# Hybrid decoder layer on eight cores: Exp's table loaded between query evictions, bank waits ahead of the value projection, an earlier first cast and more products of zeros

## The chip, the cores and the metric

The kernel runs on the 8 cores of one Trainium2 chip. Each core computes one batch element (4096 tokens of 1024 channels) by itself; the cores share nothing but the memory. The metric is the device time in microseconds of the slowest core, the median over runs.

## What is computed

The reference, cut to what matters (8 query heads and 2 key and value heads of 64, window and block 128):

```python
xn = rms_norm(h, mix_norm)
q, k, v, cb, cc, cx, ga, gc = split(xn @ w_in + b_in)
attn = sliding_window_attention(q, k, v, sinks)      # softmax with a sink in the sum
conv = cb * causal_depthwise_conv(cc * cx, conv_w)
h = h + (sigmoid(ga) * (attn @ w_attn_branch) + sigmoid(gc) * (conv @ w_conv_branch)) @ w_out
hn = rms_norm(h, ffn_norm)
gate, val = split(causal_depthwise_conv(hn @ w_up, ffn_conv_w))
h = h + (silu(gate) * val) @ w_down
return rms_norm(h, final_norm)
```

## The kernel before

The sequence is worked off in 8 tiles of 512 tokens (t = 0 to 7, L = 7), each of 4 blocks of 128 rows (s or c). First the mixer (attention and convolution) runs over all tiles, then the feed-forward part runs over all of them; between the two, h and its normed rows hn go through DRAM. All weights of a part lie in SBUF as bf16. They are cast from float32 by DMAs that GpSimd (POOL) issues: `load_mixer(n)` (L981) for the 19 loads of the mixer, all in tile 0, `load_up` and `load_down` for the feed-forward part, from tile 7 on.

Each engine has a program written out by hand, with semaphores between them. The order of a mixer tile on TensorE (PE): four query projections and K's (`project`, L382), the value projection in four groups of eight 128-column products (L528), the scores of block 0 (`scores`, L401), then for each block c: the projections cx, cc, cb (L382), attention times value (`pv`, L424), the scores of block c + 1. After the blocks come the gates: ga and gc of channel groups 0 and 1 (items 18, 19, 21, 22), the two branch products per channel group (L563, L569) with the other gates between them, and at last the output projection (`wout`, L442), 64 products. In tiles 0 and 7 (`turned`) PE transposes the attention rows itself (`turn_attn`, L434); in the others a DMA that SyncE (SP) issues does it. The normed rows of x of tiles 1 to 7 are transposed by DMA into nT (L1157).

The eight PSUM banks go round in the order of `psum_order`: the n-th use of a bank waits, in `bank_free(key)`, until the use eight places earlier has been read out. `scores_ready(t, qb)` gathers the waits ahead of a block's scores: for block 0 that Q and K are evicted (qk_done) and that the last tile's K and V were kept (kvh_done), then the banks of the four scores and of cx. For block 0 it is called at s == 3 in the value projection, for the others ahead of `pv`.

ScalarE (ACT) evicts Q (L694) and K (L699) by Identity, takes Exp of the scores (L651), evicts cx (L708), copies turned rows (`turned_rows`, L657) and takes the sigmoids of the gates (L724); it also takes the squares of rows for the norms (L615). Its functions need tables; a load (ACT_TABLE_LOAD) is put in automatically in front of the first function that the current table lacks. VectorE (DVE) adds the value's bias (L890), masks the exponentials (L810), then runs per block the convolution: CX = cc * cx (L901), three taps (L908, L913), convT (L919), and the attention's normalisation (L781, L786, L797), and the mask of the next block.

The start: SP loads the first four blocks of x, ACT squares them, POOL computes the root (`root`, L999, L1007), DVE (blocks 0, 1; L873) and ACT (blocks 2, 3; L630) scale them, PE transposes them (`turn_x0`, L486), DVE writes them to nT (`x0_turned`, L855), and PE projects the queries by halves (`project_half`, L495). Between these PE multiplies zeros (`warm(n)`, L474: n products of 512 columns into a bank that is not in use).

Of the kernel before, what the change touches and what calls it, by code (L numbers as in the profile page):

```python
# [7 lines left out]
F32 = mybir.dt.float32  # L8
BF16 = mybir.dt.bfloat16
AF = mybir.ActivationFunctionType  # L10
# [54 lines left out]
def psum_order(ntiles):  # L65

    order = [("nx", 0, s) for s in range(NSUB)]
    for t in range(ntiles):
        order.extend([("q", t, g) for g in range(4)])
        order.extend([("k", t), ("v", t)])  # L70

        def scores(qb):
            for pc in ([1] if (t == 0 and qb == 0) else [0, 1]):
                for kv in range(2):
                    order.append(("sc", t, qb, pc, kv))
        scores(0)
        turned = t == 0 or t == ntiles - 1
        for c in range(4):
            order.extend([("cx", t, c), ("cc", t, c)])
            if turned and c > 0:  # L80
                order.append(("at", t, c - 1))
            order.extend([("cb", t, c), ("p0", t, c), ("p1", t, c)])
            if c < 3:
                scores(c + 1)
        order.extend([("ga", t, 0), ("gc", t, 0)])
        if turned:
            order.append(("at", t, 3))
        order.extend([("ga", t, 1), ("gc", t, 1), ("ab", t, 0), ("vb", t, 0), ("ab", t, 1), ("vb", t, 1)])
        for c in range(2, 8):
            order.extend([("ga", t, c), ("gc", t, c), ("ab", t, c), ("vb", t, c)])  # L90
        for s in range(NSUB):
            order.extend([("wo", t, s, 0), ("wo", t, s, 1)])
    for t in range(ntiles):
        for j in range(22):
            order.extend([("up", t, 2 * j), ("up", t, 2 * j + 1)])
        for s in range(NSUB):
            order.extend([("dd", t, s, 0), ("dd", t, s, 1)])
    order.append(("dd", ntiles - 1, 3, 2))
    return {key: u for u, key in enumerate(order)}, order
# [14 lines left out]
def build_nc(ntiles):  # L114
# [15 lines left out]
    with ExitStack() as ctx:  # L130
# [5 lines left out]
        def sb(name, shape, dt):  # L136
            n = 4 if dt == F32 else 2
            for k in shape[1:]:
                n *= k
            here = place[0]  # L140
            place[0] += (n + 31) // 32 * 32
            return at(name, shape, dt, here)

        def newsem(name):
            return ctx.enter_context(nc.semaphore(name))
# [10 lines left out]
        sk = sb("sk", [128, 8], F32)  # L156
        den = sb("den", [128, 8], F32)
        rcp = sb("rcp", [128, 8], F32)
        mhalf = sb("mhalf", [128, 1], F32)
        ones64 = sb("ones64", [128, 64], BF16)  # L160
        W = sb("W", [128, NSLOT, 1024], BF16)
# [48 lines left out]
        bank_full = [newsem("bank_full%d" % b) for b in range(8)]  # L210

        sk_done = newsem("sk_done")
        sq_done = newsem("sq_done")
        x0a_done = newsem("x0a_done")
        qk_done = newsem("qk_done")
# [90 lines left out]
        def turned(t):  # L306

            return t == 0 or t == L
# [60 lines left out]
        def tensor_program(pe):  # L369
# [14 lines left out]

            def scores_ready(t, qb):

                if qb == 0:
                    pe.wait_ge(qk_done, 5 * t + 5)
                    if t > 0:
                        pe.wait_ge(kvh_done, 2 * t - 1)  # L390
                for pc in ([1] if (t == 0 and qb == 0) else [0, 1]):
                    for kv in range(2):
                        bank_free(pe, ("sc", t, qb, pc, kv))
                bank_free(pe, ("cx", t, qb))
# [75 lines left out]
            def warm(n):  # L470

                b = USE[("q", 0, 3)] % 8
                for _ in range(n):
                    pe.matmul(ps[0:64, b * 512:(b + 1) * 512], ones64[:, :], PT[0][:, 0:512], start=True, stop=True)  # L474
# [23 lines left out]
                    ins.then_inc(full(key)[0], 1)  # L498

            turn_x0(0)  # L500
            warm(2)
            turn_x0(1)
            warm(3)
            pe.wait_ge(nT0_done, 2)
            project_half(0, 0)
            turn_x0(2)
# [7 lines left out]
            for t in range(ntiles):  # L514
# [6 lines left out]
                key = ("v", t)  # L521
                b = USE[key] % 8
                bank_free(pe, key)
                for s in range(NSUB):
                    if s == 3:
                        scores_ready(t, 0)
                    for kc in range(8):
                        ins = pe.matmul(ps[:, b * 512 + s * 128:b * 512 + (s + 1) * 128], nT[:, kc, s * 128:(s + 1) * 128],  # L528
                                        ap[:, kc * 128:(kc + 1) * 128], start=kc == 0, stop=kc == 7)
# [13 lines left out]
                        scores(t, c + 1)  # L543
                project(t, 18)
                project(t, 19)
                if turned(t):
                    turn_attn(t, 3)
                project(t, 21)
                project(t, 22)
                for c in range(8):  # L550
                    it = 18 + 3 * c
# [57 lines left out]
        def scalar_program(act):  # L609
# [78 lines left out]
            for t in range(ntiles):  # L688
                for g in range(4):
                    key = ("q", t, g)  # L690
                    act.wait_ge(*full(key))
                    if t > 0:
                        act.wait_ge(*full(("sc", t - 1, 3, 1, 1)))
                    act.activation(out=QT[:, g, :], in_=bank(key), func=AF.Identity, bias=cc(C_BIAS + ITEMS[g][2]),  # L694
                                   scale=1.0).then_inc(qk_done, 1)
                act.wait_ge(*full(("k", t)))
                if t > 0:
                    act.wait_ge(kvh_done, 2 * t - 1)
# [13 lines left out]
                    if c < 3:  # L712
                        scores(t, c + 1)
                for c in range(8):
                    if turned(t) and c == 1:
                        turned_rows(t, 3)
                    if c < 3:
                        act.wait_ge(convT_done, 4 * t + 4)
                    else:
                        act.wait_ge(mg_done, 8 * t + c - 2)  # L720
                    for i, kind in enumerate(("ga", "gc")):
                        key = (kind, t, c)
                        act.wait_ge(*full(key))
                        act.activation(out=tmp[(2 * c + i) % 6][:], in_=bank(key), func=AF.Sigmoid,  # L724
                                       bias=cc(C_BIAS + ITEMS[18 + 3 * c + i][2]), scale=1.0).then_inc(sig_done, 1)
                    if 0 < t < L and 1 <= c <= 4:
                        x_square(t + 1, c - 1)
                if t == 0:
# [40 lines left out]
        def vector_program(dve):  # L769
# [99 lines left out]
            for s in range(NSUB):  # L869
                if s < 2:  # L870
                    dve.wait_ge(rs_done, n_row("x", 0, s))
                    dve.wait_ge(x_in[s], 16)
                    dve.tensor_scalar(out=xsb[s][:], in0=X[:, s, :], scalar1=rs[:, s:s + 1], scalar2=0.0,  # L873
                                      op0=ALU.mult, op1=ALU.add).then_inc(x0v_done, 1)
                else:
                    x0_turned(s - 2)
            x0_turned(2)
            x0_turned(3)
            dve.wait_ge(cst_in, 16)
            dve.wait_ge(cbf_in, 16)  # L880
            for t in range(ntiles):
# [95 lines left out]
        def gpsimd_program(pool):  # L977
# [50 lines left out]
            pool.memset(Vt[:, :, :, 64:66], 1.0).then_inc(set_done, 1)  # L1028
            pool.wait_ge(set_done, 4)
            pool.memset(PT[0][:, 0:512], 0.0).then_inc(zero_done, 1)  # L1030
            root("x", 0, 0)
            load_mixer(0)
            load_mixer(1)
            load_mixer(2)
            root("x", 0, 1)
# [327 lines left out]
```

## Time and profile before

| | us |
|---|---|
| median of 3 runs | 1681.65 (1681.08 to 1812.45) |
| profiled execution, its own time | 1681.02 |
| its span, slowest core | 1679.5 (the 8 cores: 1676.8 to 1679.5) |
| mean granted TensorE clock of the cores | 0.997 to 0.998 |
| mixer, tile 0, to PE's first product of tile 1 | 111.0 |
| mixer, tiles 1 to 7 | 650.1 (761.1 - 111.0) |
| feed-forward part, from PE's first product | 918.4 |

Times in the profile count from the span's start. A group of instructions is named by its line; "L382 x24" are 24 products in a row. Ends of products are modelled: a stream of products of 512 columns starts one every 0.216 us, and each is shown as 0.38 us long. Idle time in brackets is that of the engine just before the group, with what released it. The granted clock is given as a share of full speed: 1.00 is 2.4 GHz, 0.50 is 1.2 GHz.

### The profile page before, as it was taken

To read this page: it belongs to the slowest core of one execution; us is meant where nothing else is said; L and a number is where in the kernel's file an instruction comes from. 1 tells how busy PE (TensorE), PEld (TensorE's weight loads), DVE (VectorE), ACT (ScalarE), POOL (GpSimd) and SP (SyncE) were. 2 spreads that over 40 slices of the span, in tenths; PEclk is the share of its full clock that TensorE was granted. 3 is DMA by queue.
4 is the path that set the end of the run, shared out by engine and by line. 5 is a ranking of instruction groups with operands and counts; after the bars stand their busy time and mean duration, and the time that the engine had idled before them with its cause. 6 is when DMAs were issued, how large, how long until landed. Compare 5 with 4: busy or idle time off the path is not lost.

```text
span 1679.5 us, 28623 instructions; the slowest of 8 cores (1676.8 to 1679.5 us)
## 1 busy us (share of the span) xinstructions
PE 1659.6 (99%) x8387; PEld 766.0 (46%) x8387; DVE 960.4 (57%) x1422; ACT 689.6 (41%) x1388; POOL 531.9 (32%) x906
## 2 busy tenths in 40 slices
PE   8999999999999999999999999999999999999998
PEld 5444444444444444444444444444444444444444
DVE  3546564645455464537728647467376485574672
ACT  4344343434434343425515435345154253352451
POOL 4131304141312313135414324234144143342441
PEclk9999999999999999999999999999999999999999
DMA  9981321304040413689921130120221201201201
GB/s 177 168 225 40 95 70 51 111 18 143 7 151 14 124 41 85 105 150 196 145 73 53 26 100 2 51 76 1 64 64 26 78 23 39 89 1 51 76 1 51
DMA packets 115481, 128.47 MB, mean 76 GB/s; under 512 B 79232, under 2 KB 79488, under 8 KB 115328
## 3 DMA queue, kind: packets, MB, share of 16 engines
q1 hardware_dynamic: 99408, 95.96, 19.6%
q0 software_dynamic: 15632, 30.41, 11.7%
q8 instruction: 71, 1.16, 0.3%
q14 instruction: 82, 0.67, 0.1%
q10 hardware_dynamic: 288, 0.27, 0.0%
HBM read 96.21 MB, written 41.94 MB: 82 GB/s over the span
## 4 chain that ended last, share of the span: by engine, by line
PE 95%; DVE 2%; issue 1%; DMA 1%; ACT 1%; DVEq 0%; POOL 0%; POOLq 0%; ACTq 0%
PE ps L592 36%; PE ps L382 24%; PE ps L465 18%; PE ps L442 7%; PE ps L563 3%; PE ps L569 3%; PE ps L528 1%; PE ps L401 1%; PE ps L424 1%; DVE s_tmp L913 1%; PE ps L495 1%; DMA s_W<-wst 0%; DVE s_CX L901 0%; ACT s_PT L651 0%; PE ps L453 0%
## 5 line engine op out<-in xcount | busy, mean ns | idle before, releaser
L592 PE MATMUL ps<-s_hnT,s_W 128*128 128x512 bf16 x2816 | 609.1, 379 | 0.0
L955 DVE SCALAR_TENSOR_TENSOR s_tmp<-ps,s_cst,s_tmp 128x511 f32<-128x511 f32 x704 | 478.2, 743 | 117.6 <-POOL s_tmp L1116 102.1
L382 PE MATMUL ps<-s_nT,s_W 128*128 128x512 bf16 x2080 | 469.3, 379 | 1.6 <-DVE s_AC L919 0.8
L592 PEld LDWEIGHTS ps<-s_hnT,s_W 128*128 128x128 bf16 x2816 | 275.6, 98 | 332.1
L749 ACT ACTIVATE s_tmp<-ps,s_cst 128x512 f32<-128x512 f32 x352 | 241.1, 687 | 224.2 <-PE ps L592 216.7
L382 PEld LDWEIGHTS ps<-s_nT,s_W 128*128 128x128 bf16 x2080 | 198.3, 98 | 253.9 <-issue 25.3
L1108 POOL TENSOR_TENSOR s_actT<-s_tmp,s_tmp 128x512 bf16<-128x512 f32 x176 | 224.5, 1276 | 126.1 <-ACT s_tmp L736 126.1
L929 DVE TENSOR_TENSOR s_tmp<-ps,s_tmp 128x512 f32<-128x512 f32 x128 | 88.5, 692 | 193.4 <-PE ps L563 182.4
L1067 POOL TENSOR_TENSOR s_mergedT<-s_tmp,s_tmp 128x512 bf16<-128x512 f32 x64 | 102.3, 1599 | 219.8 <-DVE s_tmp L929 219.8
L724 ACT ACTIVATE s_tmp<-ps,s_cst 128x512 f32<-128x512 f32 x128 | 87.1, 687 | 183.6 <-PE ps L382 183.5
L615 ACT ACTIVATE s_tmp<-s_X 128x1024 bf16<-128x1024 f32 x31 | 32.8, 1057 | 244.1 <-DVE s_X L967 244.1
L999 POOL TENSOR_SCALAR s_va<-s_ss 128x1 f32<-128x1 f32 x95 | 23.3, 245 | 339.5 <-ACT s_tmp L615 247.8
L967 DVE TENSOR_TENSOR s_X<-ps,s_X 128x512 f32<-128x512 f32 x62 | 42.5, 692 | 139.8 <-PE ps L465 138.7
L736 ACT ACTIVATE s_tmp<-s_tmp 128x512 f32<-128x512 f32 x176 | 110.6, 628 | 28.0 <-DVE s_tmp L955 27.9
L1116 POOL TENSOR_TENSOR s_tmp<-s_tmp,s_fx 128x2 f32<-128x2 f32 x308 | 59.7, 195 | 193.3 <-ACT s_tmp L749 191.5
L442 PE MATMUL ps<-s_W,s_mergedT 128*128 128x512 bf16 x512 | 111.8, 379 | 0.0
L615 ACT ACTIVATE s_PT<-s_X 128x1024 bf16<-128x1024 f32 x60 | 63.2, 1053 | 95.6 <-DVE s_X L866 93.0
L651 ACT ACTIVATE s_PT<-ps 128x512 bf16<-128x512 f32 x126 | 65.1, 602 | 79.7 <-PE ps L401 79.6
L465 PE MATMUL ps<-s_W,s_actT 128*128 128x512 bf16 x378 | 91.9, 379 | 0.0
L973 DVE SCALAR_TENSOR_TENSOR s_X<-s_X,s_rs,s_G 128x1024 f32<-128x1024 f32 x31 | 39.8, 1284 | 84.4 <-POOL s_rs L1007 84.4
L465 PE MATMUL ps<-s_WDq,s_actT 128*128 128x512 bf16 x315 | 78.3, 379 | 0.0
L1057 POOL COPY s_cxh<-s_CX 128x2 f32<-128x2 f32 x32 | 6.5, 202 | 225.3 <-DVE s_CX L901 225.3
(106 smaller groups left out, 1303.1 us busy)
## 6 DMA issues: line engine op xcount, KB each, us to landing
s_X<-x SPq DMA_DIRECT2D x32, 512.0 KB, 8.1
h<-s_X SPq DMA_DIRECT2D x32, 512.0 KB, 2.6
s_X<-h SPq DMA_DIRECT2D x32, 512.0 KB, 7.8
out<-s_X SPq DMA_DIRECT2D x31, 512.0 KB, 2.6
s_W<-wst POOLq DMA_DIRECT2D x23, 512.0 KB, 13.9
s_W<-wst POOLq DMA_DIRECT2D x12, 768.0 KB, 35.0
hn<-s_xsb SPq DMA_DIRECT2D x32, 256.0 KB, 2.3
s_W<-wres POOLq DMA_DIRECT2D x2, 1024.0 KB, 67.3
```

What stands on the lines that cost most here:

```text
L382: ins = pe.matmul(bank(key), ap[:, kc * 128:(kc + 1) * 128], nT[:, kc, :], start=kc == 0, stop=kc == 7)
L442: ins = pe.matmul(bank(key), mergedT[:, kc, s * 128:(s + 1) * 128], W[:, NI_MIX + kc, hh * 512:(hh + 1) * 512], start=kc == 0, stop=kc == 7)
L465: ins = pe.matmul(bank(key), actT[:, j, s * 128:(s + 1) * 128], ap[:, hh * 512:(hh + 1) * 512], start=j == 0, stop=j == 21)
L592: ins = pe.matmul(bank(key), W[:, m, kc * 128:(kc + 1) * 128], hnT[:, kc, :], start=kc == 0, stop=kc == 7)
L615: act.activation(out=junk, in_=src, func=AF.Square, scale=1.0 / 32.0, accum_out=ss[:, col:col + 1]).then_inc(sq_done, 1)
L724: act.activation(out=tmp[(2 * c + i) % 6][:], in_=bank(key), func=AF.Sigmoid, bias=cc(C_BIAS + ITEMS[18 + 3 * c + i][2]), scale=1.0).then_ ...
L736: act.activation(out=tmp[2 * j % 6][:], in_=tmp[2 * j % 6][:], func=AF.Silu).then_inc(silu_done, 1)
L749: act.activation(out=tmp[m % 6][:], in_=bank(key), func=AF.Identity, scale=cc(C_FW + m * 3 + 2)).then_inc(fa_done, 1)
L929: dve.tensor_tensor(out=x[:], in0=bank((kind, t, c)), in1=x[:], op=ALU.mult).then_inc(gm_done, 1)
L955: dve.scalar_tensor_tensor(out=a[:, lo:T], in0=bank(("up", t, m))[:, 0:T - lo], scalar=cc(C_FW + m * 3 + kk), in1=a[:, lo:T], op0=ALU.mult ...
L1067: pool.tensor_tensor(out=mergedT[:, c, :], in0=tmp[2 * c % 6][:], in1=tmp[(2 * c + 1) % 6][:], op=ALU.add).then_inc(mg_done, 1)
L1108: pool.tensor_tensor(out=actT[:, j, :], in0=tmp[2 * j % 6][:], in1=tmp[(2 * j + 1) % 6][:], op=ALU.mult).then_inc(act_done, 1)
```

## The change

- ACT: in tiles 1 to 7, after the eviction of query group 2, an Exp of one column (mhalf to the new tile `tab`), with a semaphore `tab_done`. Exp's table is loaded in front of it.
- PE: `scores_ready(t, 0)` is called ahead of the value projection, without the wait for qk_done; that one stays at s == 3.
- PE, ACT and the order of banks: in tiles 0 and 7 the transposing of the last block of attention rows comes after the projection of ga 1, and ACT's copy of it after ga 1's sigmoid.
- The start: `warm(2)` and `warm(3)` become `warm(9)` and `warm(6)`; DVE writes block 0's turned rows before it scales block 1 (before: after), the others in the order of blocks; POOL issues the first cast once the first block of x has landed, ahead of the first root.

```diff
-        order.extend([("ga", t, 0), ("gc", t, 0)])
+        order.extend([("ga", t, 0), ("gc", t, 0), ("ga", t, 1)])
         if turned:
             order.append(("at", t, 3))
-        order.extend([("ga", t, 1), ("gc", t, 1), ("ab", t, 0), ("vb", t, 0), ("ab", t, 1), ("vb", t, 1)])
+        order.extend([("gc", t, 1), ("ab", t, 0), ("vb", t, 0), ("ab", t, 1), ("vb", t, 1)])
...
-                if qb == 0:
-                    pe.wait_ge(qk_done, 5 * t + 5)
-                    if t > 0:
-                        pe.wait_ge(kvh_done, 2 * t - 1)
+                if qb == 0 and t > 0:
+                    pe.wait_ge(kvh_done, 2 * t - 1)
...
             turn_x0(0)
-            warm(2)
+            warm(9)
             turn_x0(1)
-            warm(3)
+            warm(6)
...
                 bank_free(pe, key)
+                scores_ready(t, 0)
                 for s in range(NSUB):
                     if s == 3:
-                        scores_ready(t, 0)
+                        pe.wait_ge(qk_done, 5 * t + 5)
...
                 project(t, 19)
+                project(t, 21)
                 if turned(t):
                     turn_attn(t, 3)
-                project(t, 21)
                 project(t, 22)
...
                                    scale=1.0).then_inc(qk_done, 1)
+                    if t > 0 and g == 2:
+                        if t > 1:
+                            act.wait_ge(tab_done, t - 1)
+                        act.activation(out=tab[:], in_=mhalf[:, 0:1], func=AF.Exp).then_inc(tab_done, 1)
...
                 for c in range(8):
-                    if turned(t) and c == 1:
-                        turned_rows(t, 3)
...
                                        bias=cc(C_BIAS + ITEMS[18 + 3 * c + i][2]), scale=1.0).then_inc(sig_done, 1)
+                        if turned(t) and (c, i) == (1, 0):
+                            turned_rows(t, 3)
...
                                       op0=ALU.mult, op1=ALU.add).then_inc(x0v_done, 1)
-                else:
-                    x0_turned(s - 2)
-            x0_turned(2)
-            x0_turned(3)
+                x0_turned(s)
...
             pool.memset(PT[0][:, 0:512], 0.0).then_inc(zero_done, 1)
+            pool.wait_ge(x_in[0], 16)
+            load_mixer(0)
             root("x", 0, 0)
-            load_mixer(0)
             load_mixer(1)
```

## Rows read from the trace of the kernel before

**Rows 1.** The page, part 1: busy time, share of the span, instructions.

```profile
PE 1659.6 (99%) x8387; PEld 766.0 (46%) x8387; DVE 960.4 (57%) x1422; ACT 689.6 (41%) x1388; POOL 531.9 (32%) x906
```

**Rows 2.** PE's waits: who waited for whom, us in total, times, longest.

```profile
PE ps L424 <- DVE s_CX L901: 3.0, 7, 0.5
PE ps L528 <- issue: 2.2, 7, 0.4
...
PE ps L495 <- DMA s_W<-wst: 1.6, 1, 1.6
PE ps L486 <- DVE s_xsb L873: 1.4, 1, 1.4
...
PE ps L434 <- DVE s_arow L797: 0.3, 1, 0.3
```

**Rows 3.** Timeline, tile 2, value projection: start, us, engine, line, operation, [idle before].

```profile
301.73 0.69 ACT L694 ACTIVATE s_QT<-ps,s_cst 128x512 bf16<-128x512 f32 x1 [1.04 <-PE ps L382]
...
303.45 0.69 ACT L694 ACTIVATE s_QT<-ps,s_cst 128x512 bf16<-128x512 f32 x1 [1.04 <-PE ps L382]
...
304.86 1.50 PE L528 MATMUL ps<-s_W,s_nT 128*128 128x128 bf16 x24
305.18 0.69 ACT L699 ACTIVATE s_KT<-ps,s_cst 128x512 bf16<-128x512 f32 x1 [1.04 <-PE ps L382]
...
306.65 0.61 PE L528 MATMUL ps<-s_W,s_nT 128*128 128x128 bf16 x8 [0.28 <-issue]
```

**Rows 4.** The same timeline, from the scores to attention times value of block 0.

```profile
307.19 0.61 PE L401 MATMUL ps<-s_QT,s_KT 64*128 64x512 bf16 x4
307.43 0.69 DVE L890 TENSOR_TENSOR s_Vt<-ps,s_cst 128x512 bf16<-128x512 f32 x1 [4.59 <-PE ps L528]
307.71 1.28 ACT L651 ACT_TABLE_LOAD   x1 [1.85 <-PE ps L401]
...
307.73 5.35 PE L382 MATMUL ps<-s_nT,s_W 128*128 128x512 bf16 x24
309.01 2.06 ACT L651 ACTIVATE s_PT<-ps 128x512 bf16<-128x512 f32 x4
...
311.17 1.23 DVE L810 TENSOR_TENSOR s_PT<-s_PT,s_cbf 128x2048 bf16<-128x2048 bf16 x1 [3.05 <-ACT s_PT L651]
312.31 0.75 DVE L901 SCALAR_TENSOR_TENSOR s_CX<-ps,s_cst,s_tmp 128x512 f32<-128x512 f32 x1
...
313.50 0.64 PE L424 MATMUL ps<-s_Vt,s_PT 128*128 128x65 bf16 x16 [0.42 <-DVE s_CX L901]
```

**Rows 5.** The same timeline, one block later.

```profile
318.85 0.75 DVE L901 SCALAR_TENSOR_TENSOR s_CX<-ps,s_cst,s_tmp 128x512 f32<-128x512 f32 x1
...
321.07 5.58 PE L382 MATMUL ps<-s_nT,s_W 128*128 128x512 bf16 x24
```

**Rows 6.** Busy time by stretch: length, busy us of each engine, clock, DMA.

```profile
15.00:21.00 6.00, 5.92 (x36) 4.63 (x37) 1.75 (x2) 1.54 (x3) 6.00 (x9) 0.50 1.10 163
```

**Rows 7.** Tile 0's end: last cast, weights of L442, last transpose, tile 1.

```profile
L981 POOL DMA_DIRECT2D s_W<-wres x1: 747/747/747, 24.6 to 24.6; - x1
...
DMA to landing us min/median/max: 71.6/71.6/71.6
...
96.65 1.39 PEld L442 LDWEIGHTS ps<-s_W,s_mergedT 128*128 128x128 bf16 x7
...
L1157 SPq DMA_TRANSPOSE s_nT<-s_xsb x2: 1231/1231/1231, 105.7 to 107.6; - x2
...
DMA to landing us min/median/max: 3.1/3.1/3.1
...
110.96 0.99 PEld L382 LDWEIGHTS ps<-s_nT,s_W 128*128 128x128 bf16 x6 [0.61 <-issue]
```

**Rows 8.** Timeline, ACT, the first table load of the feed-forward part.

```profile
768.73 0.16 ACT L754 ACTIVATE s_uh<-ps 128x2 f32<-128x2 f32 x1
768.91 1.28 ACT L736 ACT_TABLE_LOAD   x1
```

More of the change, by code:

```diff
@@ L158, in build_nc @@
         rcp = sb("rcp", [128, 8], F32)
+        tab = sb("tab", [128, 1], F32)
         mhalf = sb("mhalf", [128, 1], F32)
@@ L212, in build_nc @@
         sk_done = newsem("sk_done")
+        tab_done = newsem("tab_done")
         sq_done = newsem("sq_done")
```

## The prediction

> **What bounds the kernel now.** I read the page first: PE is busy in 99% of the span [rows 1], so the only time that this change can take away is the 1% in which PE stands, or time that it adds. The second view is the list of PE's waits [rows 2]. It holds 3.0 us before L424 (seven times, one in each of tiles 1 to 7), 2.2 us before L528 (seven times, with no releaser, which is PE's own issuing), 1.6 us and 1.4 us once each at the start, and 0.3 us before L434. The third view is the timeline of tile 2, which the other tiles from 1 to 7 repeat to within some 0.1 us [rows 3, 4].
>
> Rows 3 are the tile's opening. The value projection (L528) begins at 304.86 and its last eight products at 306.65; 24 small products do not take 1.8 us, and the row gives 0.28 us of issuing. K's eviction ended at 305.18 + 0.69 = 305.87, so it is not late: what stands there is `scores_ready(t, 0)`, seven waits in a row at s == 3 (qk_done, kvh_done, four scores' banks, the bank of cx), some 0.04 us each.
>
> Rows 4 are the chain behind it. Scores at 307.19, table load 307.71 to 308.99, four exponentials 309.01 to 311.07, mask (L810) 311.17 to 312.40, CX (L901) at 312.31, and PE, whose 24 products would let it start L424 at about 313.08, starts at 313.50: 0.42 us. PE's wait names CX, but CX came late because the mask did, the mask because the exponentials did, and those stood 1.28 us behind the table load. After it DVE is the slower one: from CX of block 0 to CX of block 1 pass 318.85 - 312.31 = 6.54 us, and the 24 products of block 1 take 5.58 us where those of block 0 took 5.35 [rows 4, 5]. The 0.23 us too many are holds inside the group (cc's bank is freed by the convT product of the block before). Blocks 1 to 3 hold PE about 0.6 us in sum. So in these tiles PE's end of the block loop is set by when DVE's chain begins.
>
> **Table load.** The load of 1.28 us leaves the path between scores and exponentials and goes behind the eviction of q 2, which ends at 301.73 + 0.69 = 302.42. With it go one activation of 128x1; I put it between 0.2 us and a whole eviction's 0.69. The next eviction could start at 303.45 and now starts at 303.9 (at worst 304.4), ends by 304.6 (at worst 305.1), and K's starts at 305.18 as before [rows 3]. Cover: the 1.04 us in which ACT waits for each projection. If that cover were gone, K's eviction would be late, and next its wait at s == 3. Identity and Square need no second load: the trace has seven loads on L651 and none on the evictions, so Exp's set serves both. In exchange the exponentials begin as soon as scores are there. Nothing but ACT's own evictions is queued behind the new instruction.
>
> **Bank waits.** Six of the seven waits go ahead of the value projection. The latest of what they wait for is q 2's eviction, 302.42, which is 2.4 us before 304.86, so none blocks. Behind them is the value projection itself; they are issued while PE still works off wide products, where rows 4 and 5 show eight waits before each L424 without a gap of their own. I cost them at nothing, and the 0.28 us at s == 3 go but for one wait's 0.04.
>
> **The sum in a tile.** Scores and cx start 0.28 us earlier: 306.91 and 307.45. Exponentials run from 307.4 to 309.5, the mask ends at about 310.9. CX now waits for cc's projection: its sixteenth product ended at 307.73 + 15 x 0.216 + 0.38 = 311.35, is now at 311.07, and a release takes the 0.17 us that lie between L528's end (307.26) and the value's addition (307.43) [rows 3, 4]. CX starts at 311.24 instead of 312.31: 1.07 us. L424 starts where PE's own products let it, 0.70 us earlier (0.28 + 0.42), and the other 0.35 comes back in blocks 1 to 3, as the holds of 0.6 us shrink until DVE's 1.05 is reached. The lower bound is 0.7 per tile, no hold shrinking; the upper is 0.7 + 0.6 = 1.3. DVE's chain decides, hence 1.05, minus 0.04 for the wait that stays: 1.01, times 7 tiles = 7.1 us.
>
> **Transpose of the last block.** In tiles 0 and 7 `turn_attn(t, 3)` moves behind the projection of the gate ga 1 (eight products, 1.73 us). The 0.3 us before L434 [rows 2] go in tile 7. ACT's copy goes behind ga 1's sigmoid; L563 wants it only after the next projection, 1.73 us later, in which one sigmoid (0.69) and one copy fit. Sum 0.3 us; bounds 0 and 0.3.
>
> **The start.** Casting W0 before the first row's root lets it land earlier; the wait that it ends is 1.6 us. More products of zeros (7 more before the second turn, 3 more after it) cost 10 x 0.216 us, against PE's waits of 1.4 and 1.6 us in the same places [rows 2]. In DVE's queue block 0's turned rows now stand before block 1's scaling; the first projection wants both blocks, and DVE has the same four instructions ahead of it in either order. From 15 to 21 us the granted clock is 0.50, that is 1.2 GHz, with PE busy 5.92 us [rows 6]: if the filling keeps it at 2.4 GHz, up to 3 us can go. So the start alone is worth 0.5 to 3 us.
>
> I count nothing of it. The casts are one long queue of transfers. Its last load is issued at 24.6 and lands 71.6 us later, at 96.2, while PE loads its first weights of L442 at 96.65 [rows 7]: PE can be 0.45 us earlier there and no more. Behind it, the last transpose of tile 1's rows is issued at 107.6 and lands at 110.7, and PE's weights for tile 1 come at 110.96, after 0.61 us idle: PE stands there for the transpose already. These rows of x are loaded behind the casts, not behind PE. So tile 1 begins when it did (bounds 0 and 0.3), however good the start is; and the first cast's place moves bytes forward, it does not take them away. If the whole queue did run earlier, tile 0 could give up to 1.5 us; if W0's packets delay the rows of x at the start, it could cost 0.5.
>
> **Sum.** 7.1 + 0.3 + 0 = 7.4 us off the profiled execution's 1681.0: 1673.6. The runs shown have their lowest at 1681.08 and their median at 1681.65, 0.1 and 0.6 above it; I add 0.4: 1674.0 us.
>
> **A rule against it.** The row says that a switch costs ACT 1.28 us: the exponentials start at 309.01, 0.02 us behind the load's end, and the load at 768.91 begins 0.02 us after another activation ended [rows 4, 8]. The Trainium skill (ScalarE: Activation LUTs, What ACT_TABLE_LOAD costs) adds about 1.38 us of draining to a load of 1.283 us, 2.66 in all. The trace agrees with the load alone: by the page's figure the result would be close to the first rival below, by the rows the switch is hidden.
>
> **Rivals.**
> First, the switch costs more in its new place, and K's eviction is what the value projection waits for. For it speaks that ACT has only 1.04 us of cover; against it the 0.57 us between 304.6 and 305.18. If ACT loses as much again as the load's 1.28 us, q 3 is evicted from 305.2 and K is done at 306.6 instead of 305.87, the last value products start 0.1 us later than before instead of 0.28 earlier, and CX starts 1.05 - 0.4 = 0.65 us earlier: 7 x 0.65 + 0.3 = 4.9, 1676.5 us. The same time comes out if the holds in blocks 1 to 3 don't shrink (7 x 0.7). Chance 0.22.
> Second, PE, early in tile 0, stands before L442 for the last cast, up to some 2 us, and the granted clock falls as it did at the start. In its favour is that it fell in a wait of 1.6 us; against it, that PE had been idle more than once before that wait, and here comes from 80 us of full work. Price: 6 us at half clock, 3 us [rows 6], less the 0.45 by which L442 begins earlier, so 1676.6. The Trainium skill (TensorE: Matmul & The Clock Gate, HAM oscillation) tells of bursts between transfers that return to the low clock. Chance 0.1.
> Third, the casts as a whole run ahead and tile 0 keeps part of its start: 1.5 us more, 1672.5. Chance 0.1.
> Fourth, on the other side: the same wait before L442 with a low clock that stays. It makes the kernel slower only where half clock lasts over 15 us, as it has 7.4 us to eat up, and the longest low stretch in the trace is 7. Twice that, 14 us and a wait of 2 us more, gives 1683. Chance 0.02.
> Fifth, the change doesn't do what it says: the early load is followed by another set's load at the evictions, and Exp's comes back on the path. The trace excludes it; 1681 us or so, chance 0.02.
>
> **How the numbers follow.** The forecast has 0.54, from 1673.0 to 1675.2 by its own terms (0.85 to 1.15 per tile). The two rivals near 1677 add 0.32 and the third 0.1. The range from 1672.0 to 1678.0 takes in these and leaves out about 0.15, at both ends. Two per cent are 34 us, about what a measurement can tell from no change, and no case reaches it: faster 0.01, same 0.97, slower 0.02.
>
> **What would show it.** In tiles 1 to 7 the table load stands between two evictions of q, none is left between scores and exponentials; PE's list has no 3.0 us before L424 and at most 0.3 before L528; CX starts some 6.4 us after the value projection, not 7.45; the tiles' starts draw together by 1 us each. In tile 0 PE starts its projections before 15.08 at granted clock 1, and then stands before L442 or at tile 1's first product, with the last cast still landing near 96 us. The prediction is wrong if tile 0 is shorter by more than 0.5 us, if K's eviction moves, or if L424 goes on waiting because CX is held by something that I did not see (POOL's halo copies, for one).

## The result and the profile after

The median is 1671.7 us over six runs (1671.1 at the lowest), forecast were 1674.0 with a range of 1672.0 to 1678.0. The ratio to the kernel before, from undisturbed runs of both, is 0.9945 (95% interval 0.9928 to 0.9963), about 9.2 us; single runs of either kernel can be disturbed by tens to hundreds of us, so the median of all six runs of the kernel before (1747) says nothing, and ratios and medians further down are of undisturbed runs. The profiled execution takes 1671.39 us after 1681.02, its span 1669.8 after 1679.5: 9.7 us. So the change goes the way that was forecast, and further: 7.4 us had been summed. It stays far below 2% of the time, as forecast.

Two marks on PE divide the span: its first product of tile 1 and its first of the feed-forward part. Between them lie tiles 1 to 7, which I call the stretch. (The rows 3 to 5 ahead, called tile 2 there, are those of t = 3, the third tile after tile 0; nothing in the sum hangs on its number. Its blocks do matter: the 24 products at 321.07 in rows 5 are those of block 2, not of block 1. And the feed-forward part's first product starts at 760.92 before, not 761.1, so tiles 1 to 7 took 649.9 us on that core, not 650.1.)

| | before | after |
|---|---|---|
| PE's first product of tile 1, profiled core | 110.99 | 110.13 |
| the same, mean over the 8 cores (lowest to highest) | 109.66 (108.50 to 110.99) | 109.46 (108.40 to 110.13) |
| stretch of tiles 1 to 7, mean over the cores (scatter) | 649.84 (0.2) | 641.11 (0.1) |
| tiles 1 to 7 on the profiled core | 92.62, 92.62, 92.53, 92.53, 92.89, 92.88, 93.86 | 91.37, 91.38, 91.37, 91.38, 91.74, 91.73, 92.17 |

The stretch gives 8.7 to 8.8 us on each core; the rest is tile 0, where the cores scatter by more than what is left. Page, part 1, of the kernel after, against rows 1:

```profile
PE 1656.0 (99%) x8397; PEld 765.7 (46%) x8397; DVE 961.0 (58%) x1422; ACT 691.3 (41%) x1395; POOL 530.9 (32%) x906
```

PE's waits after, against rows 2:

```profile
PE ps L474 <- POOL s_PT L1032: 2.1, 1, 2.1
PE ps L486 <- DVE s_xsb L878: 1.2, 2, 1.0
PE ps L495 <- DMA s_W<-wst: 0.9, 2, 0.7
PE ps L384 <- DMA s_nT<-s_xsb: 0.9, 1, 0.9
PE ps L384 <- DVE s_AC L921: 0.6, 2, 0.4
PE ps L442 <- DMA s_W<-wres: 0.5, 1, 0.5
```

The seven waits before L424, the seven before the last value products and the one before L434 are gone. Two are new, and both are in tile 0: for the last cast before L442, and for tile 1's transposed rows.

Timeline of the kernel after, the same tile as in rows 3 to 5 (it begins at 292.88, before at 296.23):

```profile
298.37 0.69 ACT L695 ACTIVATE s_QT<-ps,s_cst 128x512 bf16<-128x512 f32 x1 [1.04 <-PE ps L384]
299.08 1.28 ACT L700 ACT_TABLE_LOAD   x1
...
300.37 0.20 ACT L700 ACTIVATE s_tab<-s_mhalf 128x1 f32<-128x1 f32 x1
300.48 0.67 ACT L695 ACTIVATE s_QT<-ps,s_cst 128x512 bf16<-128x512 f32 x1
301.51 1.95 PE L529 MATMUL ps<-s_W,s_nT 128*128 128x128 bf16 x32
301.83 0.69 ACT L704 ACTIVATE s_KT<-ps,s_cst 128x512 bf16<-128x512 f32 x1 [0.67 <-PE ps L384]
303.39 0.61 PE L401 MATMUL ps<-s_QT,s_KT 64*128 64x512 bf16 x4
303.63 0.69 DVE L892 TENSOR_TENSOR s_Vt<-ps,s_cst 128x512 bf16<-128x512 f32 x1 [4.14 <-PE ps L529]
303.93 5.35 PE L384 MATMUL ps<-s_nT,s_W 128*128 128x512 bf16 x24
303.93 2.07 ACT L652 ACTIVATE s_PT<-ps 128x512 bf16<-128x512 f32 x4 [1.42 <-PE ps L401]
...
306.10 1.23 DVE L815 TENSOR_TENSOR s_PT<-s_PT,s_cbf 128x2048 bf16<-128x2048 bf16 x1 [1.77 <-ACT s_PT L652]
307.80 0.75 DVE L903 SCALAR_TENSOR_TENSOR s_CX<-ps,s_cst,s_tmp 128x512 f32<-128x512 f32 x1 [0.48 <-PE ps L384]
...
309.12 0.65 PE L424 MATMUL ps<-s_Vt,s_PT 128*128 128x65 bf16 x16
```

The table load stands behind query 2's eviction and costs 1.28 us and nothing more; the next eviction starts at 300.48, K's at 301.83, 8.95 us into the tile, as before. CX is now released by PE's own product of cc (3.87 us after cx's first product; 3.79 had been summed). It starts 14.92 us into the tile instead of 16.08 (312.31 - 296.23): 1.16 us earlier. The first L424 comes 16.24 us into the tile instead of 17.27: 1.03 us.

One thing is to be seen by comparing starts instead of idle times. From the first value product to the scores pass 303.39 - 301.51 = 1.88 us, before 307.19 - 304.86 = 2.33 [rows 3, 4]: 0.45 us less, where rows 3 name 0.28 of idle time. From cx's first product to L424 pass 5.19 us, before 5.77: 0.58, where rows 4 name 0.42. Both times 0.16 us are missing from the idle time, and that is what a product of 512 or of 128 columns is shown longer than PE needs before the next can start (0.38 against 0.216; 0.22 against 0.055). A hole (time in which PE could have started its next product and did not) is shown shorter by this when it stands behind a product.

What L424 did not bring came in block 1. The 24 products of blocks 1 and 2, before and after:

```profile
314.61 5.50 PE L382 MATMUL ps<-s_nT,s_W 128*128 128x512 bf16 x24
321.07 5.58 PE L382 MATMUL ps<-s_nT,s_W 128*128 128x512 bf16 x24
```

```profile
310.24 5.37 PE L384 MATMUL ps<-s_nT,s_W 128*128 128x512 bf16 x24
316.57 5.58 PE L384 MATMUL ps<-s_nT,s_W 128*128 128x512 bf16 x24
```

Block 1's hold is gone, 0.13 us, and 1.03 + 0.13 is the 1.16 by which DVE's chain starts earlier. The holds of 0.23 us in blocks 2 and 3 are as they were.

### The profile page after: what moved, and what is told of

Read it like the earlier page. It is cut to its first block, busy times and chain, and to the rows that moved or that the text cites. A ratio compares the mean times of both kernels' runs of the same rounds, so it can differ in the third digit from the quotient of the medians.

```text
span 1669.8 us, 28657 instructions; the slowest of 8 cores (1668.1 to 1669.8 us)
## 1 busy us (share of the span) xinstructions
PE 1656.0 (99%) x8397; PEld 765.7 (46%) x8397; DVE 961.0 (58%) x1422; ACT 691.3 (41%) x1395; POOL 530.9 (32%) x906
## 3 DMA queue, kind: packets, MB, share of 16 engines
q8 instruction: 71, 1.16, 0.3%
## 4 chain that ended last, share of the span: by engine, by line
PE 92%; another core or an unknown queue 5%; DMA 1%; DVE 1%; issue 0%; SPq 0%; ACT 0%; POOL 0%; DVEq 0%; POOLq 0%; ACTq 0%
PE ps L593 36%; PE ps L384 23%; PE ps L465 18%; PE ps L442 6%; PE ps L564 3%; PE ps L570 3%; PE ps L401 1%; DMA s_X<-x 1%; PE ps L529 1%; PE ps L424 1%; PE ps L453 0%; DVE s_tmp L915 0%; SPq L1148 0%; DMA s_nT<-s_xsb 0%
## 5 line engine op out<-in xcount | busy, mean ns | idle before, releaser
L957 DVE SCALAR_TENSOR_TENSOR s_tmp<-ps,s_cst,s_tmp 128x511 f32<-128x511 f32 x704 | 477.9, 743 | 117.8 <-POOL s_tmp L1119 102.4
L442 PE MATMUL ps<-s_W,s_mergedT 128*128 128x512 bf16 x512 | 111.8, 379 | 0.5 <-DMA s_W<-wres 0.5
L442 PEld LDWEIGHTS ps<-s_W,s_mergedT 128*128 128x128 bf16 x512 | 49.9, 98 | 61.2 <-issue 0.9
```

Source lines behind the costliest of these rows:

```text
L442: ins = pe.matmul(bank(key), mergedT[:, kc, s * 128:(s + 1) * 128], W[:, NI_MIX + kc, hh * 512:(hh + 1) * 512], start=kc == 0, stop=kc == 7)
L957: dve.scalar_tensor_tensor(out=a[:, lo:T], in0=bank(("up", t, m))[:, 0:T - lo], scalar=cc(C_FW + m * 3 + kk), in1=a[:, lo:T], op0=ALU.mult ...
```

## The experiments

Fifteen runs of twelve kernels (the changed one among them, again), on four chips. The chips' own times differ by some us, in tile 0 and in the feed-forward part (918.6 us on three of them, 921 to 932 on most cores of the fourth, with after_den, after_oldstart, swap_only and cast_only), so I compare totals on one chip only and read the stretch everywhere: it agrees to 0.3 us between the cores and to 0.1 between the chips, where one kernel ran on several. "T1" is PE's first product of tile 1, mean over eight cores (lowest to highest).

| kernel | stretch | T1 | ratio to before (95%) |
|---|---|---|---|
| before | 649.8 | 109.7 (108.5 to 111.0) | |
| after | 641.1 | 109.5 (108.4 to 110.1) | 0.9945 (0.9928 to 0.9963) |
| t_only | 644.8 | 111.7 (110.7 to 112.8) | none, median 1677.6 |
| w_only | 646.6 | 111.7 (110.3 to 112.4) | none, median 1679.3 |
| t_and_w | 641.6 | 111.4 (110.3 to 112.4) | none, median 1676.0 |
| start_only | 649.8 | 111.8 (110.7 to 112.8) | none, median 1683.0 |
| after_again | 641.1 | 110.5 (109.2 to 113.1) | 0.9947 (0.9929 to 0.9965) |
| double_waits | 655.2 | 110.4 (109.5 to 111.4) | 1.0033 (1.0019 to 1.0047) |
| after_dve | 644.8 | 110.0 (109.2 to 110.5) | 0.9974 (0.9962 to 0.9985) |
| after_g1 | 641.1 | 110.1 (109.6 to 111.1) | 0.9948 (0.9933 to 0.9964) |
| after_den | 638.3 | 109.6 (108.8 to 110.1) | 0.9940 (0.9921 to 0.9959) |
| after_oldstart | 641.2 | 109.8 (108.6 to 111.1) | 0.9945 (0.9929 to 0.9960) |
| swap_only | 649.4 | 109.6 (108.4 to 111.8) | 1.0022 (1.0004 to 1.0040) |
| cast_only | 649.9 | 109.4 (108.6 to 110.3) | 1.0009 (0.9990 to 1.0029) |
| pair_after | 641.1 | 112.5 (110.7 to 115.2) | 0.9956 (0.9943 to 0.9969) |
| pair_oldstart | 641.1 | 111.7 (110.2 to 113.8) | 0.9951 (0.9938 to 0.9964) |
| pair_den | 638.3 | 112.0 (110.5 to 113.5) | 0.9934 (0.9921 to 0.9947) |

**One part at a time.** The question is whether the surplus comes from holes that are larger than they are shown (theory A) or from elsewhere (theory B). The kernel before has no profile on the chip of these runs; start_only, which leaves tiles 1 to 7 alone, gives 649.8 there too.

```diff
+                    if t > 0 and g == 2:      # t_only: this alone
+                        act.activation(out=tab[:], in_=mhalf[:, 0:1], func=AF.Exp)
+                scores_ready(t, 0)            # w_only: this alone, ahead of the loop over s
```

t_only:

> The kernel before with the early Exp alone (table load behind query 2's eviction in tiles 1 to 7). I read PE's stretch from its first product of tile 1 to its first product of the feed-forward part: 649.9 us before, 641.1 with the whole change. Theory A (the idle time shown on PE is 0.16 us too short at each hole, because a product is shown 0.38 us long while the next may start after 0.216): the hole before the first L424 is 0.58 us, CX of block 0 comes 0.7 us earlier, each tile gains 0.6 to 0.7, the stretch is 645.3. Theory B (the idle column is the whole hole, 0.42, and the surplus of the whole change over my sum comes from elsewhere): 0.42 per tile, the stretch is 647.0. If the load cost more than 1.28 us in its new place, K's eviction would be late and the hole before the last L528 products would grow from 0.28.

w_only:

> The kernel before with the bank waits alone moved ahead of the value projection. Theory A: from the first product of the value projection to the scores pass 1.88 us instead of 2.33 in every tile, 0.45 less, and all that follows moves with it, DVE's chain too, since the table load stays behind the scores: 7 x 0.45 = 3.1, the stretch of tiles 1 to 7 is 646.8. Theory B: 7 x 0.28 = 2.0, 647.9. In tile 0 0.1 to 0.2 us, hidden behind tile 1's rows.

t_and_w:

> Both of these and nothing else of the change. Theory A: 7 x 1.16 = 8.1, stretch 641.8; L424 of block 0 comes 5.19 us after cx's first product instead of 5.77. Theory B: no more than 7 x 0.70 + what holds in blocks 1 to 3 give back, 642.5 to 645. The difference to the whole change's 641.1 in tiles 1 to 7 is the transposing of the last block alone.

Measured are 644.8, 646.6 and 641.6: gains of 5.0, 3.3 and 8.2 us, that is 0.72, 0.47 and 1.17 per tile. Theory A had said 4.5, 3.1 and 8.1, theory B 2.9, 2.0 and at most 7.4. Theory B is out in each of the three. In t_only theory A is 0.5 short too: a tile gains the 0.71 us by which CX starts earlier (15.37 us into the tile instead of 16.08), not PE's hole of 0.58. The two parts add up (8.3 against 8.2). Timeline of t_only, the hole before the last value products and the first L426, which is L424 in the kernel before:

```profile
306.97 0.61 PE L530 MATMUL ps<-s_W,s_nT 128*128 128x128 bf16 x8 [0.28 <-issue]
...
308.05 5.35 PE L384 MATMUL ps<-s_nT,s_W 128*128 128x512 bf16 x24
313.24 0.65 PE L426 MATMUL ps<-s_Vt,s_PT 128*128 128x65 bf16 x16
```

and of w_only (L422 is L424 there):

```profile
305.23 1.95 PE L527 MATMUL ps<-s_W,s_nT 128*128 128x128 bf16 x32
307.11 0.61 PE L399 MATMUL ps<-s_QT,s_KT 64*128 64x512 bf16 x4
307.65 5.35 PE L382 MATMUL ps<-s_nT,s_W 128*128 128x512 bf16 x24
312.24 0.75 DVE L900 SCALAR_TENSOR_TENSOR s_CX<-ps,s_cst,s_tmp 128x512 f32<-128x512 f32 x1
313.58 0.64 PE L422 MATMUL ps<-s_Vt,s_PT 128*128 128x65 bf16 x16 [0.58 <-DVE s_CX L900]
```

Each part removes its own hole and leaves the other's: with the load moved, 5.19 us from cx to L426 and still 0.28 before the last value products; with the waits moved, 1.88 us from value to scores and 5.93 us to L422. In w_only CX starts 5.13 us after the scores (312.24 - 307.11), before 5.12: the whole chain behind the scores moved with them. L422 follows CX by 1.34 us in this tile and by 1.19 in most others, as before; the block behind it is held by that much less, and the tile is no longer for it.

The transposing of the last block alone (the diff is that of the change for tiles 0 and 7):

> The kernel before with the transposing of the last block alone moved behind ga 1's projection in tiles 0 and 7. Theory A (hole of 0.31 + 0.16): stretch 649.84 - 0.47 = 649.4, all of it in tile 7; theory B 649.5. In tile 0 nothing. The total stays within 0.5 us of before.

The stretch is 649.4, on the same chip 649.9 without it (cast_only): 0.4 to 0.5 us, theory A's 0.47 rather than 0.31, all in tile 7 (93.39 us after 93.86). The total of this run is 0.2% above before, and its interval excludes 1; its chip showed a mean granted clock of 0.991 to 0.998, and the feed-forward part, which the edit doesn't touch, took up to 929.3 us instead of 918.6 on its cores. I take the stretch, and leave the total open.

**What a wait costs.**

```diff
                     if s == 3:
                         scores_ready(t, 0)
+                        scores_ready(t, 0)
```

> The kernel before with scores_ready(t, 0) called twice at s == 3, so 14 waits in a row instead of 7 (none of the seven new ones has anything to wait for), nothing else. If each wait costs PE the same and the seven of before make the hole of 0.45 us, about 0.065 each, the stretch of tiles 1 to 7 grows by 7 x 0.45 = 3.1, to 653.0. If part of the first seven was hidden behind queued products, each costs more than 0.065 and the growth is larger, up to 4. If the hole were K's eviction or some other release, the new waits cost nothing and it stays 649.8.

Timeline of double_waits, value projection and scores:

```profile
306.76 1.50 PE L529 MATMUL ps<-s_W,s_nT 128*128 128x128 bf16 x24
309.31 0.61 PE L529 MATMUL ps<-s_W,s_nT 128*128 128x128 bf16 x8 [1.06 <-issue]
309.85 0.60 PE L401 MATMUL ps<-s_QT,s_KT 64*128 64x512 bf16 x4
```

From value to scores pass 3.09 us, 0.76 more than before; the stretch grew by 5.3, 0.76 in each of seven tiles. None of the seven new waits has anything to wait for, so each costs 0.11 us, more than either number expected. Seven of them would then cost 0.76 and showed 0.45: about 0.3 us must have been hidden, as I take it behind products queued ahead, which no run here varies. In the changed kernel six stand behind the 512-column products of K, and the value projection starts 8.63 us into the tile, as before: there they cost nothing.

**The start.** The four parts of the start alone, and the first cast alone:

> The kernel before with the start alone changed (first cast, DVE's order, 9 and 6 products of zeros). Tiles 1 to 7 as before, 649.9. If tile 0 is held by the last cast and by tile 1's rows, PE's first product of tile 1 stays within the scatter of the cores (mean of eight 109.7 before, 109.5 with the whole change): total 0 to 0.4 us faster. If the earlier cast brings the whole queue of casts forward (the profiled core's 0.86 us), the mean over the cores falls by 0.9 and the total by 0.9. PE's projections run at clock 1 from 15 us on and PE stands before L442 or tile 1's first product.

> The kernel before with the first cast alone issued ahead of the first root. Stretch 649.8. If the queue of casts has its end moved by it, PE's first product of tile 1, in the mean over the cores, comes earlier than in swap_only of the same chip by up to 0.8 us (that much earlier the cast is issued); if the DMA engines were busy with x anyway, both means agree to within their scatter of some 0.3.

And the reverse, the changed kernel with the old start, here and again in one set of rounds with the changed kernel:

> The changed kernel with the old start (cast after the first root, 2 and 3 products of zeros, DVE's old order). Stretch 641.1. If the start is hidden behind the casts and tile 1's rows, the total is that of the changed kernel to within 0.5 us, ratio to before 0.995; if the start gave the 0.86 us that the profiled core showed, the total is 0.9 us worse than the changed kernel.

> The changed kernel as it is, on the same chip as the next three. Tiles 1 to 7 take 641.1 us again on every core, as in its first profile; PE's first product of tile 1 scatters by a us or so between the cores. If the gain of 0.86 us in tile 0 that the profiled core showed were the change's own, it would come again here against the chip's kernel before; if it is scatter, this number is arbitrary to half a us.

> The changed kernel, timed beside the next two on one chip. Stretch of tiles 1 to 7 641.1; total about 9 us under the chip's kernel before, 8.7 of it from that stretch. What is left to tile 0 is the difference to the next run.

> The changed kernel with the old start, on the same chip and in the same rounds. If tile 0 is held by its transfers, the two totals agree within 0.4 us; if the start brings the casts or tile 1's rows forward, this one is 0.4 to 1 us slower. In the earlier runs, on different chips, the mean of PE's first product of tile 1 was 109.5 to 110.5 us with the new start and 109.6 to 109.8 with the old.

Busy time by stretch, kernel after, against rows 6, and then its timeline at tile 0's end:

```profile
15.00:21.00 6.00, 5.20 (x53) 1.00 1.06 162
```

```profile
95.28 13.97 PE L442 MATMUL ps<-s_W,s_mergedT 128*128 128x512 bf16 x64 [0.47 <-DMA s_W<-wres]
...
110.13 3.18 PE L384 MATMUL ps<-s_nT,s_W 128*128 128x512 bf16 x14 [0.87 <-DMA s_nT<-s_xsb]
```

(The row's columns are length, PE busy, clock, DMA share, GB/s.) The granted clock is 1.00 from 15 to 21 us where it was 0.50, so the filling does what it is meant to. The first cast is issued at 6.90 instead of 7.73 and lands at 14.83 instead of 14.95: what PE wins comes from the clock, not from the cast. K's projection begins at 23.96 instead of 25.86, PE is 1.9 us ahead, and then stands for the last cast and for the rows. The rows decide: the last transpose of tile 1's rows lands at 109.35 in the mean over the cores before, and PE's first product follows at 109.66, 0.2 to 0.4 us later on every core. With the start alone T1 is 111.8, on the same chip 111.7 without it; its total is 1683.0, and the kernel before had 1683.8 and 1684.9 on that chip, too few runs to say more. In the pair T1 is 112.5 with the new start and 111.7 with the old, the ratios 0.9956 and 0.9951. The cast alone gives 109.4, the swap on its chip 109.6. Nowhere does the new start take off more than the cores scatter. The 0.86 us of the profiled core did not come again; they lie within the scatter of the transfers.

The scatter has a tail that the new start can lengthen. In pair_after the slowest core of the profiled execution got its last cast late: PE, done with L570 at 96.3, waited 3.39 us. Its timeline, and its busy time and granted clock by stretch (columns as above):

```profile
99.73 15.66 PE L442 MATMUL ps<-s_W,s_mergedT 128*128 128x512 bf16 x64 [3.39 <-DMA s_W<-wres]
```

```profile
96.00:102.00 6.00, 2.61 (x11) 0.91 0.95 299
102.00:108.00 6.00, 6.00 (x24) 0.80 0.32 77
108.00:114.00 6.00, 6.00 (x30) 1.00 1.02 265
```

The clock fell to its lower level for a part of both stretches: 24 products in 6 us, where the row after it has 30 at 1.00. The 64 products of L442 took 15.66 us instead of 13.97, and this core began tile 1 at 115.2, the latest of the eight.

It is not alone. On 10 of the 136 cores in the 17 profiles the clock fell at this place, around a wait for the last cast that is shown as 2.2 to 3.4 us; eight other cores waited 2.2 to 2.8 us there and kept 1.00, and none with a shorter wait lost it. One of the ten is the slowest core of after_again (wait 2.58, T1 113.1, the end of its chip's scatter):

```profile
96.00:102.00 6.00, 4.43 (x13) 0.72 0.89 282
```

On the pair's chip it is four cores of eight in pair_after, two in pair_den and one in pair_oldstart. Three falls more, at 1.7 us each, are 0.6 us in the mean of eight: most of the 0.7 us by which the new start's T1 is later there. With one profile of each this is a hint, not a proof, that the new start can cost.

A try to shorten the way from the last rows to tile 1:

```diff
-                        if t == 0 and s == 3:
+                        if t == 0 and s == 1:
                             sp.dma_start(out=G1[:], ...)
```

> The changed kernel with the load of the norm's weights (G1) ahead of the second block of x of tile 1, not ahead of the fourth. Theory (tile 1 begins when its last rows are transposed, and these come late because all of DVE's row products and POOL's roots crowd behind G1): the row products of blocks 0 and 1 are out of the way before the roots of 2 and 3, the last transpose lands up to 1 us earlier, and PE's first product of tile 1 comes where PE itself is ready, 13.85 us after L442's start: 0.3 us earlier in the mean over the cores, up to 0.9 on the worst. Tiles 1 to 7 stay 641.1. If the last cast alone holds tile 0, nothing changes.

T1 is 110.1 where after_again has 110.5 on that chip, the ratios are 0.9948 and 0.9947, and PE's list still has 1.1 us for the rows on the profiled core: nothing gained that can be told. The first transpose of tile 1's rows is issued at 99.8 us in the mean instead of 102.4, the last at 106.8 in both, and PE waits for the last.

**What sets a tile's gain.** The forecast had said that DVE's beat (the time from one CX to the next) decides what comes of PE's holes. The first test fills two gaps of DVE, with the mask ahead of the attention rows:

```diff
+                    attn_den(t, c, (0,))          # ahead of the convT product
...
                 dve.reciprocal(out=rcp[:], in_=den[:]).then_inc(rcp_done, 1)
+                if between:
+                    mask(t, c + 1)
```

> The changed kernel with DVE's order per block in tiles 1 to 6 filled: the first addition of den goes ahead of the convT product, and the next block's mask between the reciprocal and the product with it, where DVE stood 0.17 us each on its own results. Theory (DVE's beat of 6.53 us per block holds PE, whose own work is 6.3): the beat falls to about 6.2, the holds of 0.24 us inside the projections of blocks 1 and 2 go, 0.5 per tile, stretch 641.1 - 3.0 = 638.1. If the holds are PE's own issuing and not DVE, the stretch stays 641.1.

It was slower than the changed kernel by 3.6 us in the stretch. PE's waits and its timeline in after_dve:

```profile
PE ps L384 <- DVE s_arow L806: 4.4, 18, 0.3
```

```profile
315.39 0.75 DVE L806 TENSOR_TENSOR s_arow<-ps,s_rcp 128x256 bf16<-128x256 f32 x2
315.96 1.89 PE L384 MATMUL ps<-s_nT,s_W 128*128 128x512 bf16 x8 [0.23 <-DVE s_arow L806]
```

cb's bank is the one that the first attention rows (p0) free, and they now came 1.0 us later (5.75 us behind CX instead of 4.74). Eighteen holds of 0.2 to 0.3 us as shown, with 0.16 more in each. A wait had taken the place of another, which I had not looked for. The second test leaves the rows and the mask alone and moves both additions of den:

```diff
+                    attn_den(t, c)
                     dve.wait_ge(*full(("cb", t, c)))
```

> The changed kernel with both additions of den ahead of the convT product in DVE's order, all else and the mask behind the attention rows as they were. The order tried before failed on the bank of cb, which the first attention rows free (L384 waited for L806 18 times); here these rows come earlier, not later. Theory (DVE's beat holds PE through the banks of cc): DVE's beat per block falls from 6.53 by two gaps of 0.17 us to about 6.2, below PE's own 6.3, the holds of 0.24 us in blocks 2 and 3 and the two of 0.4 us go: 0.5 us in each of seven tiles, stretch of tiles 1 to 7 637.6 instead of 641.1, total 3.5 us below the changed kernel. If the holds are PE's own, 641.1.

> The changed kernel with both additions of den ahead of the convT product, in the same rounds. The stretch was 638.3 on all eight cores before, so the total should be 2.8 us below the changed kernel's, whatever the chip.

DVE's timeline in after_den, and the 24 products of block 2:

```profile
307.26 0.75 DVE L905 SCALAR_TENSOR_TENSOR s_CX<-ps,s_cst,s_tmp 128x512 f32<-128x512 f32 x1 [0.48 <-PE ps L384]
...
310.30 0.23 DVE L785 TENSOR_TENSOR s_den<-ps,s_sk 128x4 f32<-128x4 f32 x2
310.56 0.75 DVE L924 SCALAR_TENSOR_TENSOR s_AC<-ps,s_cst,s_tmp 128x512 bf16<-128x512 f32 x1
...
313.59 0.75 DVE L905 SCALAR_TENSOR_TENSOR s_CX<-ps,s_cst,s_tmp 128x512 f32<-128x512 f32 x1
...
316.02 5.38 PE L384 MATMUL ps<-s_nT,s_W 128*128 128x512 bf16 x24
```

From CX to CX pass 6.33 us, which is PE's own time for a block; the group takes 5.38 instead of 5.58. The stretch is 638.3 on all eight cores of both chips, 2.8 us below the changed kernel (3.5 expected; the two holds of 0.23 us per tile are gone, two of 0.37 in the stretch stay). In the rounds on one chip its median is 1672.1 against 1676.4 of the changed kernel and 1675.3 of the one with the old start. The intervals of the ratios (0.9921 to 0.9947 and 0.9943 to 0.9969) still touch, so 2.8 us is shown by the stretch and the total only agrees with it. It is the best kernel of this study.

## Why the prediction was wrong

**The bound and the places** were right: the holes before L424, before the last value products and before L434 in tile 7 are gone; beside them only holds in the block loop changed, by 0.1 to 0.2 us each.

**The table load** was right in place and price. It takes 1.28 us in its new place, the small activation 0.20, query 3's eviction starts 0.4 us late and K's on time. The first rival (the switch costs as much again, 1676.5) did not happen, and the 2.66 us for a switch that the Trainium skill names (ScalarE: Activation LUTs, What ACT_TABLE_LOAD costs) show in no row of either kernel: 1.28 us do.

**The bank waits** cost nothing ahead of the value projection, as said, but for a reason that was only half right: they cost 0.11 us each, not 0.04, and some 0.3 us of seven was hidden. The one that stayed at s == 3 shows no hole, where I had kept 0.04 for it.

**The sum in a tile is the step that failed**: "Scores and cx start 0.28 us earlier", "L424 starts where PE's own products let it, 0.70 us earlier (0.28 + 0.42)", and so "1.01" per tile. I took the idle time shown for the whole hole. Start to start the holes were 0.45 and 0.58 us, PE gained 1.03, and DVE's chain 1.16 where 1.05 was summed; the 0.04 for the wait that stays fell away too. Measured are 1.24 in tiles 1 and 2, whose holes were larger, and 1.15 in tiles 3 to 6. The mechanism stood: PE's end of the block loop moved by DVE's 1.16, not by its own 1.03. But the holds of blocks 1 to 3 gave back 0.13 us, all in block 1, where the sum wanted 0.35. The term was mis-sized by 0.15 to 0.25 us, seven times over, 1.2 us in sum. The runs t_only and w_only show it part by part.

**The transpose of the last block** was mis-sized in the same way, 0.3 for 0.43 to 0.47. Tile 7 as a whole gave 1.69.

**Tile 0** was right in its mean: 0.2 us. The start runs at full clock, PE gets ahead by 1.9 us, and the last cast and tile 1's rows take it back. On the slowest core it was 0.86 us, above the bound of 0.3 and the 0.5 that the prediction had named as a sign of being wrong. What I did not weigh is scatter: the same kernel's T1 goes from 109.5 to 112.5 in the mean from chip to chip and over 4.5 us between the cores of one profile. My bounds of 0 and 0.3 us for the end of tile 0 were those of a mechanism, while the slowest core decides the time. The second rival (the clock falls in the wait before L442) did not happen in the profiled execution, where the wait was 0.5 us; it did on ten cores of other profiles, with the old start too, around waits of 2.2 to 3.4 us where I had given it up to 2, and cost 1.7 us beside the wait. The third (the casts as a whole run ahead, 1672.5) is near the measured time by luck: the last cast lands at 94.9 us in the mean over the cores, before at 94.7. The fourth, in which the low clock lasts, was not seen.

**The number.** The median is 2.3 us below the forecast. The stretch is 1.3 of it (8.7 us where 7.4 were summed), the slowest core's 0.86 in tile 0 most of the rest, and that did not come again. The stretch alone would have given 1672.7, inside the range; so the mis-sized term is shown, and that the time lies 0.3 us below the range's lower end, 1672.0, is partly chance. That end is also what the working's own upper bound of 1.3 us per tile gives (7 x 1.3 + 0.3 = 9.4 us off), with nothing left for tile 0.

## What to carry to other kernels

Measure a hole from start to start, against the same group where it runs without one; the idle time shown leaves out the tail of the product ahead, here 0.16 us, which is a third of such a hole. A wait that never waits still cost PE 0.11 us here: put a run of them behind wide products, not among narrow ones. Where a ring of banks ties PE to another engine, ask for each instruction of that engine which bank it frees before moving it: one order of the same work gave 2.8 us, another took 3.6.

## What the runs showed of the hardware

A semaphore wait that is met at once costs PE about 0.11 us when several stand in a row: 14 instead of 7 lengthened each tile by 0.76 us. A table load takes 1.28 us also directly between two evictions (299.08 after 299.06), with no drain to be seen. The casts of tile 0 (13.1 MB on each core, with 4.6 MB of other transfers) have their last landing 0.9 to 3.6 us apart between the cores of a chip, while 640 us of work behind them agree to 0.3 us. After 80 us of full work the granted clock fell around waits of PE of 2.2 to 3.4 us on ten cores and stayed at 1.00 in eight waits of 2.2 to 2.8 us.
